# Adaptive-norm modulation: from a prelude of its own into the first layer's projections

### What does this kernel compute?

```python
def trunk_layer(x, cond, ctx, lp, lam_init):
    mod = (jax.nn.silu(cond) @ lp['w_ada'] + lp['b_ada'])[:, None, :]
    sh1, sc1, g1, sh2, sc2, g2 = jnp.split(mod, 6, axis=-1)
    h = rmsnorm(x, lp['g_norm1']) * (1 + sc1) + sh1
    mix, new_ctx = mixers(h, lp, lam_init, ctx)
    x = x + g1 * mix
    h = rmsnorm(x, lp['g_norm2']) * (1 + sc2) + sh2
    x = x + g2 * moe(h, lp)
    return x, new_ctx
```

### What does the change do?

1. The prelude makes only group 0 of layer 0 (shift and scale of the first norm, and a part of the rest): four units, the bias as a fifth matmul with a row of ones (`ada_bias`), one copy, four transposes, the columns copied into `mcols`, and the gain multiplied in by columns (`gcol`).
2. The other five groups, `ADA`, are made in section A of layer 0. SP loads w_ada in 40 blocks of 128 rows (1.05 MB) and five bias rows of 8 KB into three buffers: two tiles `late0` and `late1`, which the mLSTM uses later, and `gate`. After each projection u PE runs two blocks (`ada_blocks`), and after the projections 6, 9, 12, 16 and 20 the four transposes of a group (`ada_turn`). DVE copies a group's rows out (`ada_row`) and picks its columns (`ada_col`) at five places of its list; SP stores the gates. The blocks take PSUM banks 2, 3 and 1, so from u = 8 layer 0's projections all use bank 0. POOL loads `gate` behind the attention.
3. The two layers are unrolled in Python.
4. w_in, w_out, w_router and the shared expert's weights are laid out on the host so that each partition reads one long row; the gate columns are a tile of their own, `wtail`, loaded first. The short vectors are one array `prm`, spread on the host; the context keys and values, na_rpb's bias table and the mLSTM state are one load each. The gathered loads and the `mod_cols` and `na_bias` arrays in DRAM are gone.

```diff
+        def ada_step(pe, bank, k, rows):
+            for j in range(4):
+                mm = pe.matmul(PS[32 * j:32 * j + 32, bank, :], cond[:, k, :], rows[:, BLOCKS[j]], start=(k == 0), stop=False)
+            return mm
+        def ada_bias(pe, bank, row):
+            for j in range(4):
+                mm = pe.matmul(PS[32 * j:32 * j + 32, bank, :], ones[0:1, 0:32], row[0:1, BLOCKS[j]], start=False, stop=True)
...
@@ the prelude
-                    for l in range(DEPTH):
-                        for g in range(3):
-                            for u in range(4):
...
+                    for u in range(4):
+                        src = A["w_ada"][0, u * 256:(u + 1) * 256, 0:2048]
+                        sp.dma_start(raw[:, u, :, :], src.rearrange("(c p) n -> p c n", p=P)).then_inc(ring0[u], 16)
+                    sp.dma_start(x[:, 0, :], A["x_prompt"][0]).then_inc(loaded, 16)
+                    sp.dma_start(x[:, 1:3, :], A["x_sample"][0].rearrange("(t p) d -> p t d", p=P)).then_inc(loaded, 16)
...
-        with nc.Fori(0, DEPTH) as l:
+        ADA = [(0, 1), (0, 2), (1, 0), (1, 1), (1, 2)]
+        ADA_BANK, ADA_ROWS, ADA_TURN = (2, 3, 1, 1, 1), (0, 1, 0, 1, 1), (6, 9, 12, 16, 20)
+        for l in range(DEPTH):
...
+                ada = (late[0][:, 0:2048], late[1][:, 0:2048], gate[:, :, :].rearrange("p i n -> p (i n)"))
...
@@ section A, SP
+                        def weights(w, gr):
+                            nonlocal n
+                            for half in range(2):
+                                if n >= NSA:
+                                    sp.wait_ge(slot_used, n - NSA + 1)
+                                sp.dma_start(ring[:, n % NSA, :].rearrange("p (c n) -> p c n", c=4), A[w][l, gr, half]).then_inc(landed[n % NSA], 16)
+                                n += 1
+                        def ada_rows(c):
...
+                            for src in [A["w_ada"][l2, k * P:(k + 1) * P, cols]] + [A["b_ada"][l2:l2 + 1, cols]] * (k == KC - 1):
+                                if a >= 3:
+                                    sp.wait_ge(S["ada_used"], a - 2)
+                                sp.dma_start(ada[a % 3][0:src.shape[0], :], src).then_inc(ring0[a % 3], 16)
+                                a += 1
...
+                        for g in range(7):
+                            if g:
+                                weights("w_in", g)
+                            if l == 0:
+                                for c in range(6 * g, min(6 * g + 6, KC * len(ADA))):
+                                    ada_rows(c)
+                                    if c % KC == 6 and c > KC:
+                                        gates_out(c // KC - 1)
...
@@ section A, hT
-                        act.wait_ge(loaded, 16 * 11)
-                        norm_ev_act(act, 0, hT)
+                        norm_ev_act(act, l, 0, hT)
...
@@ section A, PE
+                        def ada_blocks(u):
+                            nonlocal a
+                            for c in range(2 * u, min(2 * u + 2, KC * len(ADA))):
+                                gi, k = c // KC, c % KC
+                                if k == 0 and gi == 2:
+                                    pe.wait_ge(S["proj_ev"], 8)
+                                if k == 0 and gi > 2:
+                                    pe.wait_ge(S["ada_col"], gi)
+                                pe.wait_ge(ring0[a % 3], 16 * (a // 3 + 1))
+                                ada_step(pe, ADA_BANK[gi], k, ada[a % 3]).then_inc(S["ada_used"], 1)
+                                a += 1
...
+                            if l == 0 and u in ADA_TURN:
+                                gi = ADA_TURN.index(u)
+                                pe.wait_ge(S["ada_row"], gi + 1)
+                                ada_turn(pe, ADA_BANK[gi], modr[ADA_ROWS[gi]]).then_inc(S["ada_tr"], 1)
...
@@ section A, DVE
+                            if l == 0 and i in (0, 4, 8):
+                                ada_row(2 + i // 4)
+                                ada_col(2 + i // 4)
                             outputs(i)
```

More of the change, by code:

```diff
@@ L308, in _ @@
-                    pe.wait_ge(S["csilu"], 1)
-                    n = 0
-                    for i in range(3 * DEPTH):
-                        for u in range(4):
-                            pe.wait_ge(ring0[n % NR], 16 * (n // NR + 1))
-                            for c in range(2):
-                                k = 2 * u + c
-                                for j in range(4):
-                                    mm = pe.matmul(PS[32 * j:32 * j + 32, i, :], cond[:, k, :], raw[:, n % NR, c, j * 512:(j + 1) * 512],
-                                                   start=(k == 0), stop=(k == KC - 1))
-                            mm.then_inc(slot_used, 1)
-                            n += 1
-                            if i and u == 1:
-                                columns(i - 1)
@@ L322, in _ @@
-                    columns(3 * DEPTH - 1)
+                    pe.wait_ge(S["csilu"], 1)
+                    for u in range(4):
+                        pe.wait_ge(ring0[u], 16)
+                        for c in range(2):
+                            ada_step(pe, 0, 2 * u + c, raw[:, u, c, :])
+                    pe.wait_ge(S["consts_in"], 32)
+                    ada_bias(pe, 0, brow0).then_inc(S["ada_mm"], 1)
+                    pe.wait_ge(S["ada_row"], 1)
+                    ada_turn(pe, 0, modr).then_inc(S["ada_tr"], 1)
@@ L523, in _ @@
[L523 to L531 removed]
+                        sp.dma_start(wtail[:, :, :], A["wtail"][l]).then_inc(S["tail_in"], 16)
```

331 lines of the change are left out of this document (166 added, 165 removed).

### Where does the old version spend its time?

The page is one execution under the profiler, slowest core; times in us unless marked ns, Lnnn a source line. Parts: engine busy times, 40 slices in busy tenths (PEclk is TensorE's granted clock), DMA queues, the critical chain, the costliest instruction groups (busy, mean ns, idle before and its releaser), DMA issues. The chain is left out here.

```text
span 1544.5 us, 15826 instructions
## 1 busy us (share of the span) xinstructions
PE 1326.6 (86%) x5623; PEld 661.5 (43%) x5623; DVE 585.5 (38%) x1279; ACT 296.2 (19%) x661; POOL 186.3 (12%) x198
## 2 busy tenths in 40 slices
PE   2565499899798999999995699899798999999995
PEld 0011344455655444444442444455645444444442
DVE  0000132334742534444445134233833534444445
ACT  0000211233312111111111111334212021111110
POOL 4310303100310000000001104000301000000000
PEclk9668599999788989999997699999798899999997
DMA  9997623212104869999995622221007599999996
GB/s 326 363 403 329 187 82 109 68 55 69 41 14 154 337 243 422 425 423 424 423 373 199 211 87 90 84 81 55 15 0 283 229 395 423 423 424 423 418 358 246
DMA packets 82679, 375.15 MB, mean 243 GB/s; under 512 B 17480, under 2 KB 22216, under 8 KB 60072
## 3 DMA queue, kind: packets, MB, share of 16 engines
q1 hardware_dynamic: 69320, 345.58, 56.6%
q0 software_dynamic: 12592, 26.44, 5.4%
q10 hardware_dynamic: 688, 2.11, 0.4%
HBM read 375.98 MB, written 9.02 MB: 249 GB/s over the span
## 5 line engine op out<-in xcount | busy, mean ns | idle before, releaser
L769 PE MATMUL PS<-ringA,hT 128*128 128x512 f32 x672 | 300.8, 605 | 0.9 <-PE PS L769 0.6
L1528 PE MATMUL PS<-raw,ringB 128*64 128x512 f32 x1184 | 267.1, 604 | 0.4 <-DMA raw<-in_w_up 0.4
L1778 DVE TENSOR_TENSOR acc<-acc,PS 128x512 f32<-128x512 f32 x222 | 142.7, 684 | 145.3 <-PE PS L1506 140.0
L769 PEld LDWEIGHTS PS<-ringA,hT 128*128 128x128 f32 x672 | 127.7, 193 | 162.0 <-issue 161.1
L1528 PEld LDWEIGHTS PS<-raw,ringB 128*64 128x64 f32 x1184 | 83.0, 139 | 165.6 <-issue 163.1
L316 PE MATMUL PS<-raw,cond 128*32 128x512 f32 x384 | 70.1, 870 | 78.8 <-DMA raw<-in_w_ada 59.4
L1534 PE MATMUL PS<-rawd,ringB 128*64 128x512 f32 x592 | 135.2, 598 | 0.7 <-ACT ringB L1421 0.7
L1506 PE MATMUL PS<-yh,PTb 128*128 128x512 f32 x222 | 104.2, 469 | 11.5 <-DVEq L1812 5.4
L1362 POOL DMA_INDIRECT ringB<-h_rows,idxi x41 | 40.8, 996 | 591.0 <-DVEq L1721 493.2
L1506 PE MATMUL PS<-yl,PTb 128*128 128x512 f32 x222 | 89.7, 404 | 0.0
L924 PE MATMUL PS<-ringA,hT 128*128 128x512 f32 x192 | 84.1, 594 | 4.7 <-ACT hT L723 4.7
(11 more groups left out here) (291 smaller groups left out, 1490.3 us busy)
## 6 DMA issues: line engine op xcount, KB each, us to landing
raw<-in_w_up SPq DMA_DIRECT2D x64, 2048.0 KB, 17.7
rawd<-in_w_down SPq DMA_DIRECT2D x64, 1024.0 KB, 16.6
raw<-in_w_ada SPq DMA_DIRECT2D x24, 2048.0 KB, 29.9
ringA<-in_w_in SPq DMA_DIRECT2D x28, 1024.0 KB, 5.1
raw<-in_w_up SPq DMA_DIRECT2D x56, 512.0 KB, 8.1
rawd<-in_w_down SPq DMA_DIRECT2D x28, 512.0 KB, 6.7
ringA<-in_w_out SPq DMA_DIRECT2D x8, 1024.0 KB, 5.0
ringB<-in_w_sh SPq DMA_DIRECT2D x8, 512.0 KB, 5.6
```

Source lines behind the costliest of these rows:

```text
L769: mm = pe.matmul(PS[:, u % 2, :], hT[:, k, t * P:(t + 1) * P], ring[:, s, c * 512:(c + 1) * 512], start=(k == 0), stop=(k == 7))
L1528: mm = pe.matmul(PS[half_of[i], 0, :], hTe[:, k, half_of[i]], raw[:, b, i, k, :], start=(k == 0), stop=(k == KC - 1))
L1778: return dve.tensor_tensor(at, at, PS[:, 6 + half, :], ALU.add)
```

### What were the times without the change?

| | us |
|---|---|
| median of three runs | 1541.76 |
| the three runs | 1540.56, 1541.76, 1550.88 |
| the profiled execution | 1546.09 |
| its span, first to last instruction | 1544.5 |
| prelude, to the first instruction of section A | 164.05 |
| section A of layer 0, to the first of section B | 319.94 |
| section B of layer 0, to the first of layer 1 | 360.67 |
| section A of layer 1 | 322.94 |
| section B of layer 1 and the stores, to the end of the span | 376.9 |

### What was predicted before the run?

Transfers bound the prelude's end, PE section A. From 1546.09: (a) -129, (b) -32.5, (c) +44, (d) and (e) 0, (f) -1.5 gave 1427.1, or 1422.8 from 1541.76; forecast 1424 us, range 1409 to 1445.

### Faster or slower?

Run time went down by 8.1%.

| | before | after |
|---|---|---|
| median, us | 1546.32 (4 runs, 1540.56 to 1552.27) | 1421.0 (4 runs, 1417.5 to 1427.74) |
| the profiled execution, its span | 1546.09, 1544.5 | 1417.5, 1415.7 |
| ratio, 95% interval | | 0.9191 (0.916 to 0.9222) |

The account below looks back on a forecast made before the run.

Parts of the forecast that it names:

- (a): Prelude: keeping 4 of 24 w_ada units without na_rpb gathers starts section A at 35 us, not 164.05: -129 us.
- (b): Front of section A, both layers: first projection after 14.1 us, no load waited for: -13.4 and -19.1, together -32.5 us.
- (c): Five w_ada groups moved to PE in layer 0's section A, nothing covering them: +44 us (40 to 47).
- (d): SP's queue and three 1 MB block buffers in layer 0: no wait, tight at group starts: 0 us (0 to +12).
- Rival 1: The three block buffers run dry because loads outlast their room: +15 to +30, so 1440 to 1455 us; chance 0.13.
- (e): New waits of DVE and PE among layer 0's projections: zero, or 1 to 3 us once if cover is gone.
- (f): Unrolled layers: the seam at the loop's turn falls from 5.1 towards 2.2 us: -1.5 us (0 to -3).
- Rival 2: 32-column matmuls hold layer 0's section A at 1.2 GHz: +235, a time of about 1660 us; chance 0.02.
- Rival 3: Better cover in prelude, section A fronts, blocks and seam than assumed: 1414 us; chance 0.10 beyond that.
- Rival 4: The host's long rows bring nothing, small loads being hidden; only section A's front would suffer: 1448 us; chance 0.05.

Follow-up runs that it names:

- the last experiment: Changed kernel with layer 0's w_ada blocks moved to where PE waits (weights' transposes, scores, key and query transposes): 1419.59 us, ratio to before 0.9176.
- the repeat: The changed kernel run once more, unaltered: 1422.48 us, ratio to before 0.9199.

### Why was the prediction right, and where it was not?

**(a) The prelude**: -131.8 against -129. The last unit came when it should; the tail behind its start took 5.1 us and not 7, of which 1.3 is the unit's clock (1.9 us and not 3.2). The reading of the earlier trace rows, that the gathers slow the stream, was an assumption ahead of the run and is now shown.

**(b) The front**: -12.4 and -18.1 against -13.4 and -19.1. The answer to "what is late next" was right, PE itself, by the rows of section B. The reason behind the loss in the earlier trace rows was incomplete: I took it for the loads' own length, and it was mostly a race between two queues. Of the 30.5 us, unrolling alone brings 17.9, one wait on POOL 18.4. The rest, some 6 us in each layer, is two things. hT begins at 4.1 us (10.2 and 8.8 in the unrolled kernel before) because it no longer waits for loads, and with it the gate matmuls begin 3.7 and 2.7 us sooner. And their 48 records take 7.0 and 7.4 us instead of 10.0 and 10.6, at a granted clock of 0.74 and 0.70 instead of 0.53 and 0.51. The prediction has no word for this clock, and it is also where the 2.0 us went that (b) missed: its 12.8 us came from a router that ran at 1.00 and its 15.3 from one at 0.69, and it took the middle.

**(c) The blocks**: +44.65 in one profile and +48.6 in the other (246.67 - 198.06), against +44. The unit is 1.86 us: between the bare 1.74 and the drained 1.92, 0.12 more than the bare passes, which I put down to leaving and re-entering the tiling. The Trainium skill, "TensorEngine Tiling (Array Packing)", Key Properties, says that a change of the mode drains the engine; if the 0.12 us is that drain, it is some 2.5 us of 44 in these rows. The bias rows were priced too low: half a unit is 0.96 us by the 1.92 of the sum, 4.8 for five and not 4.3, and a row measured 0.99. Nothing was hidden, as said, and the last experiment shows that some 5 us of this phase could have been.

**(d) The ring**: one wait of 0.77 us, at the place named as tight. Rival 1 stayed away with little to spare in buffers (two give 6.4 us of waits) and much in rate: the GB/s of the changed kernel from 85 to 145 us, in 40 slices, where blocks and w_in come together:

```profile
GB/s 0 180 415 415 437 437 213 76 273 426 431 426 421 431 399 360 382 426 147 16 0 218 426 60 0 0 11 224 410 235 355 404 431 431 437 431 421 431 404 268
```

Where it is busiest it moves 415 to 437, with idle stretches between. The Trainium skill, "DMA: Bandwidth & Descriptors", Specifications, has about 358 as a core's HBM limit, which the same page calls a core's share when both cores of a pair stream; one core worked here, and it moved more.

**(e) New waits**: none shows. The waits for PT and attT are the old ones (4.0 against 4.5 us in section A of layer 0).

**(f) Unrolling**: the seam fell by 2.8 us where I took 1.5 (0 to 3), right in size. But as an account of what unrolling does the term failed: "-1.5 for unrolled layers" stands against -22 us for unrolling alone. The forecast came out because the larger part of these 22 us is the same wait that (b) removes by other means, and a wait is only removed once. That this part of the total didn't depend on knowing the race was luck.

Rival 2 (half clock) did not show: 0.99 from the first projection to the transposes and 0.97 in the repeat. Rival 3, the better cover, gave some of its terms, (a) and (f) but not (c). Rival 4 was refuted as a whole, yet its sentence holds for one load: the host's long rows bring nothing for the gate columns. The other layouts of part 4 (w_in, w_out, w_router, the shared expert) were not run apart, and what they bring is open. The sum for the profiled execution was 1427.1, measured 1417.5; of the 9.6 us, 2.8 are (a), 1.3 the seam, 2.3 the rest of section A in layer 0, and 6.4 the sections B, which the repeat and the other runs show to move by as much with the clock; against these stand 3.2 that (b), (c) and the rest of section A in layer 1 missed.

### What carries over to other kernels?

When a small load lands late, look at the packet counts of all queues in that stretch before blaming its own rows: a load of a thousand short rows beside another queue's bulk loads moves at the pace of one short row for each long one. Issuing the bulk after it brought its landing from 11.3 and 15.6 us down to 4.0 and 3.5 with its short rows as they were; but look at what else is small and late, since moving one load ahead left the next one in the race. Price work that is moved under another bound by its start-to-start time in the rows (here 0.93 us a block at full clock), and put it where the busy engine waits, not merely where it fits in the code. When a change has several parts that could cure one wait, run each alone: their gains don't add.

### What did the runs show of the hardware?

- Two queues with work share the DMA engines packet by packet, whatever the packets' sizes: 249 packets with 0.91 MB beside 250 with 0.02 MB in 2.5 us.
- A load of short rows issued 0.7 us sooner landed 6.4 us sooner (5.64 against 4.97 us into the section in layer 0; 11.3 against 5.6 us to landing), in one execution of each kernel.
- The same code of section A took 349.83 and 356.56 us in two profiled executions, with granted clocks of 1.00 and 0.90 in the same window, while section A of layer 1 repeated to 0.03 us.
- 48 matmul records took 10.42 us at a granted clock of 0.50 after 9.65 and 14.30 us of idle time, 7.0 and 7.4 us at 0.74 and 0.70 in the changed kernel, and 5.5 us at 1.00 in a router.
- Gathered loads of short pieces on one queue cut a full-width stream on another from 422 to 361 GB/s; without them the same 20 us moved 419.
